# A decoder layer with an expert mixer: second key search moved ahead, expert rows 4 to 7 dotted before the last choice, marks taken off GpSimd, gates routed in one matmul per slot

**Profile.** One profiled execution on the slowest core, in us unless ns is written; L12 is line 12 of the kernel. 1 busy time (PEld: TensorE's weight loads), 2 busy tenths in 40 slices (PEclk: granted clock), 3 DMA queues, 4 the chain that ended last, 5 costly groups with the idle time before them and its releaser, 6 DMA issues. The chain is left out here.

```text
span 310.4 us, 3906 instructions; the slowest of 8 cores (291.4 to 310.4 us)
## 1 busy us (share of the span) xinstructions
PE 206.3 (66%) x1266; PEld 104.0 (33%) x1266; DVE 211.4 (68%) x674; ACT 76.8 (25%) x201; POOL 83.1 (27%) x88
## 2 busy tenths in 40 slices
PE   8999999999524920851199038398587678206674
PEld 4784554666413810230136012162122223002111
DVE  3647745445602999999957899939999998344361
ACT  3345346111003213261611012401011203002123
POOL 1200000001771000673344107252224344602400
PEclk9999999999955965776579859687768987756979
DMA  7999999999999998039329997999999999999930
GB/s 152 301 324 322 339 321 349 339 336 334 309 307 343 344 336 297 1 113 280 149 97 282 327 358 236 301 333 343 346 342 348 340 344 342 347 325 315 327 148 34
DMA packets 16535, 88.70 MB, mean 286 GB/s; under 512 B 2599, under 2 KB 3879, under 8 KB 7420
## 3 DMA queue, kind: packets, MB, share of 16 engines
q0 software_dynamic: 9520, 63.81, 61.6%
q1 hardware_dynamic: 6996, 24.66, 24.4%
HBM read 91.50 MB, written 0.26 MB: 296 GB/s over the span
## 5 line engine op out<-in xcount | busy, mean ns | idle before, releaser
L463 PE MATMUL Q<-ring,w_diag 128*64 128x512 f32 x256 | 77.8, 752 | 63.3 <-ACT w_diag L891 63.3
L463 PEld LDWEIGHTS Q<-ring,w_diag 128*64 128x64 f32 x256 | 20.5, 168 | 107.5 <-ACT w_diag L891 75.4
L1126 POOL DMA_INDIRECT ring<-experts,expert x28 | 28.2, 1008 | 90.5 <-DMA wq<-w_query 57.5
L1126 POOL DMA_INDIRECT ring<-experts,fetched x34 | 33.8, 994 | 47.4 <-PE Q L463 39.0
L1434 DVE CUSTOM_DVE_ANT_0 y_rows<-ring,Q 128x1024 f32<-128x1024 f32 x26 | 31.7, 1218 | 9.1 <-DMA ring<-experts,fetched 8.9
L1434 DVE CUSTOM_DVE_ANT_0 ring<-ring,Q 128x1024 f32<-128x1024 f32 x28 | 32.5, 1216 | 0.0
L891 ACT ACTIVATE acts<-dots,ss 128x4 f32<-128x4 f32 (+2 forms) x16 | 4.8, 297 | 92.9 <-DVE dots L1434 92.9
L1105 POOL TENSOR_TENSOR marks<-oh,mark_no 128x1024 bf16<-128x1024 bf16 (+1 forms) x5 | 12.6, 2529 | 39.2 <-DVE oh L1491 39.2
L463 PE MATMUL Q<-wq,hT 128*64 128x128 f32 x256 | 19.3, 291 | 5.3 <-issue 5.2
L891 ACT ACTIVATE w_diag<-small_t,weight 128x64 f32<-128x64 f32 x64 | 17.0, 337 | 18.0 <-DVE weight L1447 9.2
L1440 DVE CUSTOM_DVE_ANT_0 products<-ring,Q 128x1024 f32<-128x1024 f32 x16 | 19.5, 1217 | 0.6 <-issue 0.6
(11 more groups left out here) (267 smaller groups left out, 309.5 us busy)
## 6 DMA issues: line engine op xcount, KB each, us to landing
wq<-w_query SPq DMA_DIRECT2D x8, 1024.0 KB, 19.3
w_conv<-w_conv SPq DMA_DIRECT2D x12, 512.0 KB, 15.6
x<-x_cols SPq DMA_DIRECT2D x8, 264.0 KB, 7.4
w_out_conv<-w_out SPq DMA_DIRECT2D x2, 1024.0 KB, 21.2
w_out_att<-w_out SPq DMA_DIRECT2D x2, 1024.0 KB, 24.4
w_first_t<-w_first SPq DMA_DIRECT2D x8, 208.0 KB, 7.6
w_uq_t<-w_uq SPq DMA_DIRECT2D x1, 768.0 KB, 12.5
ring<-experts,fetched POOLq DMA_INDIRECT x34, 17.7
```

The costliest lines, as they stand in the source:

```text
L463: return nc.tensor.matmul(out, lhsT, rhs, start=start, stop=stop)
L1126: nc.gpsimd.indirect_dma_start(ring[:, n % SLOTS, :], None, experts_d, bass.IndirectOffsetOnAxis(ap=index, axis=0), bounds_check=NK * NK - ...
```

**Starting point.**

| what | value |
|---|---|
| median of three runs | 314.87 us |
| profiled execution, its own time | 312.26 us |
| its span on the slowest core | 310.4 us |
| spans of cores 0 to 3 | 291.4 to 293.7 us |
| spans of cores 4 to 7 | 304.4 to 310.4 us |
| busy: TensorE, VectorE, ScalarE, GpSimd | 206.3, 211.4, 76.8, 83.1 us |
| DMA | 88.70 MB, of which 63.81 MB are the gathers |

**Computes.**

```python
def peer_ffn(x, w_query, keys1, keys2, u, v):
    q = jnp.einsum('bld,df->blf', x, w_query).reshape(B, L, PEER_HEADS, 2, D_KEY // 2)
    s1 = jnp.einsum('blhd,nd->blhn', q[..., 0, :], keys1)      # 128 keys a side
    s2 = jnp.einsum('blhd,nd->blhn', q[..., 1, :], keys2)
    v1, i1 = lax.top_k(s1, 16)
    v2, i2 = lax.top_k(s2, 16)
    cand = (v1[..., :, None] + v2[..., None, :]).reshape(B, L, PEER_HEADS, 256)
    best, flat = lax.top_k(cand, 16)
    expert = (jnp.take_along_axis(i1, flat // 16, axis=-1) * 128
              + jnp.take_along_axis(i2, flat % 16, axis=-1))
    gate = jax.nn.softmax(best, axis=-1)
    act = jax.nn.gelu(jnp.einsum('bthkd,btd->bthk', u[expert], x))
    return jnp.einsum('bthk,bthkd->btd', gate * act, v[expert])

# h  = [16 meta tokens; x];  h += W_out(concat(norm(MLA attention), norm(gated short conv)))
# h  = h + peer_ffn(rms_norm(h, norm2_g), ...);  y = rms_norm(h, final_g)
```

**Patch.**

`search(1)` follows `search(0)` on TensorE, ahead of the transposes of x and the spreading of the final gain, and ScalarE takes the second query at once. VectorE makes two choices, the marks of rows 28 to 31, dots and weighs rows 0 to 3, then makes the third choice, dots and weighs rows 4 to 7, makes further marks, and only then the last choice. GpSimd no longer makes marks: for the first three blocks (20 rows) ScalarE makes them with one Copy a row, for the last two blocks (16 rows) VectorE does with one `tensor_scalar` a row. GpSimd's wait for the last query weights ahead of row 1 is gone. All cells are read in one go, behind the adds of rows 8 to 11. The gates of the mates are routed with one matmul a slot over 128 partitions (16 in all, from `gate_halves`, in which each half of the partitions has its own columns) where there were two over 64 partitions, and ahead of one group of adds.

```diff
         y_gained, y_sb = y_rows[:, 0:HALF_D], y_rows[:, HALF_D:]
-        own_ids = sb(ctx, "own_ids", [128, 2, MATCHED], mybir.dt.int32)
+        own_ids = sb(ctx, "own_ids", [128, MATCHED], mybir.dt.int32)
...
         key1, key2_bf, key2 = sb(matching, "key1", [128, MATCHED], bf16), sb(matching, "key2_bf", [128, MATCHED], bf16), sb(matching, "key2", [128, MATCHED])
-        mark_no = sb(matching, "mark_no", [128, MATCHED])
         found, other, earlier, skip = (
...
         gate_all, gate_kept = sb(matching, "gate_all", [128, MATCHED]), sb(matching, "gate_kept", [128, MATCHED])
+        gate_halves = sb(matching, "gate_halves", [128, 2, MATCHED])
         is_main = sb(matching, "is_main", [128, MAINS])
...
-        def gate_columns(s):
-            at = MATCHED * (s % (MAINS // 2))
-            return slice(at, at + MATCHED)
+        def routed_gates(s):
+            place, at = s // (MAINS // 4), 2 * MATCHED * (s % (MAINS // 4))
+            return bank(2 + place // 2, place % 2)[:, at:at + 2 * MATCHED]
...
-        keys_marked, marks_numbered, marks_valued = sem("keys_marked"), sem("marks_numbered"), sem("marks_valued")
+        keys_marked, marks_valued = sem("keys_marked"), sem("marks_valued")
         mate_dotted, pair_ready = sem("mate_dotted"), sem("pair_ready")
...
             search(0)
+            search(1)
...
                 for i in blocks:
-                    pe.wait_ge(marks_numbered, i + 1)
                     pe.wait_ge(marks_valued, i + 1)
...
                 for s in range(MAINS):
-                    for half in range(2):
-                        a = 64 * half
-                        last = mm(bank(2 + s // (MAINS // 2), half)[:, gate_columns(s)], mate_rows[a:a + 64, s, :].bitcast(f32), gate_all[a:a + 64, :],
-                                  True, True)
+                    last = mm(routed_gates(s), mate_rows[:, s, :].bitcast(f32), gate_halves[:, :, :].rearrange("p h n -> p (h n)"), True, True)
                 last.then_inc(match_summed, 1)
...
-            search(1)
             search(2)
...
             early = BLOCKS[EARLY][0]
+            add_rows(*GROUPS[1])
             turn_marks(0, early)
...
             turn_marks(early, MATCHED)
-            add_rows(*GROUPS[1])
             sum_marks(range(EARLY, len(BLOCKS)))
-            read_cells(0, 4)
             add_rows(*GROUPS[2])
-            read_cells(4, MATCHED // FOUR)
+            read_cells(0, MATCHED // FOUR)
             for n in range(3, BEFORE - 2):
...
             turn_mates()
+            route_gates()
             add_rows(*GROUPS[BEFORE - 2])
-            route_gates()
             for n in range(BEFORE, BEFORE + PAIRED):
...
                     sc.wait_ge(keys_marked, second_marked(i))
-                    act(marks[:, gs, 1, :], oh2[:, gs, :], ACT.Copy, scale=own_id[:, 0:1]).then_inc(marks_valued, 1)
+                    last = act(marks[:, gs, 1, :], oh2[:, gs, :], ACT.Copy, scale=own_id[:, 0:1])
+                    if i < EARLY:
+                        for g in range(*BLOCKS[i]):
+                            last = act(marks[:, g, 0, :], oh2[:, g, :], ACT.Copy, scale=float(MARK + g))
+                    last.then_inc(marks_valued, 1)
...
             take_query(0)
+            take_query(1)
             sc.wait_ge(final_spread, 1)
             act(final_gain[:, :], bank(3, 0), ACT.Copy).then_inc(final_ready, 1)
-            take_query(1)
             gate_of(0)
+            gate_of(1)
             take_query(2)
-            gate_of(1)
+            gelu_of(0)
+            diag_of(0)
             take_query(3)
             gate_of(2)
-            gelu_of(0)
-            diag_of(0)
+            gelu_of(1)
+            diag_of(1)
             early = BLOCKS[EARLY][0]
...
             value_marks(range(EARLY, len(BLOCKS)))
-            gelu_of(1)
-            diag_of(1)
+            gelu_of(2)
+            diag_of(2)
             copy_held()
-            for n in range(2, BEFORE - 2):
+            for n in range(3, BEFORE - 2):
                 gelu_of(n)
...
                 if k == 1:
-                    nc.gpsimd.iota(own_ids[:, 0, :], [[256, MATCHED]], base=0, channel_multiplier=1).then_inc(counted, 1)
-                    nc.gpsimd.iota(own_ids[:, 1, :], [[1, MATCHED]], base=MARK, channel_multiplier=0).then_inc(counted, 1)
+                    nc.gpsimd.iota(own_ids[:, :], [[256, MATCHED]], base=0, channel_multiplier=1).then_inc(counted, 1)
                 pool.wait_ge(x_loaded[k], 16)
                 nc.gpsimd.tensor_copy(own_x[:, k, :], x[:, k, HALO:OWN]).then_inc(own_kept, 1)
-            def number_marks(blocks):
-
-                for i in blocks:
-                    gs = slice(*BLOCKS[i])
-                    pool.wait_ge(keys_marked, second_marked(i))
-                    nc.gpsimd.tensor_tensor(marks[:, gs, 0, :], oh2[:, gs, :], mark_no[:, gs].unsqueeze(2).broadcast_to([128, gs.stop - gs.start, NK]),
-                                            ALU.mult).then_inc(marks_numbered, 1)
-
             for n in range(ROWS - TAIL):
                 p, j = row_at(n)
-                if n == SLOTS:
-                    number_marks(range(0, EARLY))
-                if n == SLOTS + FOUR:
-                    number_marks(range(EARLY, len(BLOCKS)))
                 if n == FIRST_MATCHED:
...
                     pool.wait_ge(chosen, n // PART + 1)
-                if n == 1:
-
-                    pool.wait_ge(wq_loaded[PAIRS - 1], 32)
                 if n >= SLOTS:
...
-                dve.wait_ge(counted, 4)
+                dve.wait_ge(counted, 3)
                 V.tensor_copy(iota_bf[:, :], iota)
...
                 V.tensor_scalar(tokens_bf[:, :, :], iota[:, 0:TOK].unsqueeze(1).broadcast_to([128, 2, TOK]), 1.0, None, ALU.add)
-                V.tensor_copy(mark_no[:, :], own_ids[:, 1, :])
-                chain(V.tensor_copy(own_id[:, :], own_ids[:, 0, :]))
+                chain(V.tensor_copy(own_id[:, :], own_ids[:, :]))
                 V.tensor_scalar(own_pair[:, :], own_id[:, :], float(2 * 256 * MARK), None, ALU.add)
...
                                     ALU.is_equal).then_inc(keys_marked, 1)
+                    if i >= EARLY:
+                        for g in range(*BLOCKS[i]):
+                            V.tensor_scalar(marks[:, g, 0, :], iota_bf[:, :], key2[:, g:g + 1], float(MARK + g), ALU.is_equal, ALU.mult)
                     V.tensor_tensor(oh1[:, gs, :], iota_bf[:, :].unsqueeze(1).broadcast_to(shape), key1[:, gs].unsqueeze(2).broadcast_to(shape),
...
+                V.memset(gate_halves[:, :, :], 0.0)
                 chain(V.scalar_tensor_tensor(is_main[:, :], other[:, 0:MAINS], float(256 * MATCHED), is_main[:, :], ALU.is_lt, ALU.mult))
...
                     chain(V.tensor_tensor(mate[:, :], other[:, 0:MAINS], is_main[:, :], ALU.mult))
+                for half in range(2):
+                    a = 64 * half
+                    V.tensor_copy(gate_halves[a:a + 64, half, :], gate_all[a:a + 64, :])
                 V.tensor_scalar(mate_part[:, 0, :], mate[:, :], TOK - 1, None, ALU.bitwise_and)
...
                 for s in range(a, b):
-                    routed = Q[2 + s // (MAINS // 2)][:, :].rearrange("p (h n) -> p h n", h=2)[:, :, gate_columns(s)]
                     if s >= PART:
                         dve.wait_ge(match_taken, gates_taken_over(s - PART + 1))
-                    V.scalar_tensor_tensor(halves(picked[:, s % PART, 0:2 * MATCHED]), halves(iota[:, 0:2 * MATCHED]), mate_column[:, s:s + 1], routed,
+                    V.scalar_tensor_tensor(picked[:, s % PART, 0:2 * MATCHED], iota[:, 0:2 * MATCHED], mate_column[:, s:s + 1], routed_gates(s),
                                            ALU.is_equal, ALU.mult, accum_out=mate_gate[:, s:s + 1]).then_inc(match_taken, 1)
...
             choose(1)
-            choose(2)
+            make_numbers()
+            mark_keys(range(0, 1))
             dve.wait_ge(x2_done, 1)
             dot_rows(0)
-            make_numbers()
-            for p in range(3):
+            for p in range(2):
                 gates_of_pair(p)
             weigh(0)
-            mark_keys(range(0, EARLY))
+            choose(2)
+            dot_rows(1)
+            weigh(1)
+            gates_of_pair(2)
+            mark_keys(range(1, EARLY))
             choose(3)
             mark_keys(range(EARLY, len(BLOCKS)))
-            dot_rows(1)
             gates_of_pair(3)
-            weigh(1)
             dot_rows(2)
...
             take_cells()
...
```

**Predicted.** The closing full stretch of gathers was taken as the bound, started by row 26: 15.7 us of waiting goes, less 2.5 for marks and about 2 for cells, leaves some 11; 314.9 less 11 is 304 us, range 299 to 310.

**Effect.** The kernel now needs 4.0% less time.

The changed kernel took 302.48 us (median of four runs, 302.06 to 303.28), the kernel before 314.78 (314.55 to 315.75). The ratio is 0.9601, with a 95% interval of 0.9555 to 0.9647: 12.3 us less. Measured again for the last experiments, on chip 14, it was 305.19 against 316.04 us, 0.9668 (0.9603 to 0.9733). Ratios and intervals rest on fast runs alone and medians on all runs (in a slow run the cores of one half of the chip, 0 to 3 or 4 to 7, show a lower clock and take longer), and the traced run of the kernel before counts as a slow one. The profiled run took 302.37 us, and its slowest core (core 5) spans 300.5 us; before it was core 7.

A forecast was written before the change was run, and what follows sets the result against it.

The forecast's parts named there:

- What bounds the end: The closing full stretch of gathers, DMA engines 0.98 busy from 213 to 297 us; only its start can move.
- the 15.75 us wait: VectorE's second choice waited for scores, behind TensorE's other work and a query copy that ScalarE did 7.88 us late.
- the 15.7 us would go whole: With the second search straight behind the first, scores are there when the first choice ends, near 83 us; 15.7 us goes.
- strongest way to the other side: ScalarE's lateness survives the reordering and holds up a later query, added marks delay the table 4 us: 317 us; slower 0.05.
- GpSimd's marks are off the path: GpSimd's marks were held to be off the path that leads to row 26's gather.
- VectorE's own marks: 16 small mark operations come to VectorE, an estimated 2.5 us more.
- The cells' wait for the adds: The cells now wait for the adds of rows 8 to 11, about 2 us more.
- The early gather of row 18: Issued near 121 us instead of 158, as slots come free earlier; this alone only fills idle DMA time.
- The routing: Fewer routing matmuls on TensorE were held to be off the path to row 26's gather.
- the 11 forecast: Row 26's gather, issued at 186.2 us before, goes out some 11 us earlier and the full stretch behind it shifts whole.

**Why the prediction was right, and where it was not.**

The forecast was 304 us, in a range of 299 to 310, and the changed kernel took 302.48 us, against 314.78 before.

**What bounds the end: right.** The forecast was that the kernel ends with a full stretch of gathers, and that only its start can move. After the change the DMA engines are 0.99 busy from 205 to 287 us (before, 0.98 from 213 to 297). The gather of row 26 is the first whose slot comes free only behind the match, as row 12, which holds the slot, is dotted behind it. From there to the end of the span it is 124.2 us before and 123.7 after, on the slowest cores. Over all the variants it stays between 123.7 and 126.6 us.

**The main cause of the 12.3 us: the second choice ends earlier on cores 4 to 7, on the chain that leads to row 26.** On the mean of these four cores it ends 9.6 us earlier (97.6 against 107.2 us), and row 26 goes out 10.9 us earlier (174.3 against 185.1). On cores 0 to 3 it ended at 92.5 us already before the change and ends at 92.3 after it, and row 26 moved by just 1.2 us; these cores were never the slowest. With the second search alone put back into its old place the kernel took 0.9918 of the time before, where the changed one takes 0.9601 to 0.9668, and row 26 went out at 185.4 us again on cores 4 to 7. All the rest of the change shortens the way from the end of the second choice to row 26 by 1.1 to 1.3 us.

**The step that was misread: what the 15.75 us wait was.** The forecast had the second choice wait behind TensorE's other work and behind a query copy that ScalarE made 7.88 us late. The other work is the same on all cores, and on cores 0 to 3 of the kernel before the choice didn't wait: with the search in its old place its 64 matmuls ran in one piece (78.0 to 81.7 us on core 0), and the choice started at 83.1. On core 7 the first 52 matmuls came in one piece to 81 us, the last 12 took until 89 us, and the second copy came at 97 us. So the wait was instructions that came late, on one half of the chip. Moving the search helped because it no longer falls into that time: its matmuls are done by 77.2 us, and the lateness begins at 80 to 84.

**The step that was mis-sized: that the 15.7 us would go whole.** The scores were there when the first choice ended, as forecast, and on the slowest cores the second choice started 15.9 us earlier. But it then took 16.8 us instead of 9.1, because instructions reached VectorE up to 2.6 us late while GpSimd issued the first 14 gathers: 8.3 us were left of the 15.7. With the gathers of rows 4 to 13 held until the choice was done, it took 9.3 us, and the kernel 301.07 us against 305.19 on the same chip. The forecast named as its strongest way to the other side that ScalarE's delay comes from something that the reordering doesn't remove. The delay did stay: a copy of ScalarE whose data were there at 82.8 us came at 96.9 after the change. But it took only half of the gain, and the 317 us feared did not come.

The Trainium skill's page "Runtime: NRT & Kernel Launch", section "Instruction fetch mechanics", says that the sequencer fetches its next page by its own DMA queue and that the cost is mostly hidden. In this case it isn't clear that it was hidden: the trace shows blocks of two instruction queues landing between 80 and 84 us, and the late instructions follow at 84 to 97. But they are late one by one, not once a block, and the same two queues land a block each on core 0 in that time, where nothing is late. Nor are full DMA engines enough: they were 0.98 to 1.01 busy on all eight cores from 84 to 92 us, and only four were late; and on core 5 after the change they were still 0.98 busy from 100 to 108 us, when VectorE worked 7.8 of 8 us. Which part of the path is slow, and why on one half of the chip alone, was not settled.

**The step that failed: that GpSimd's marks are off the path.** They were on it, through VectorE. Three of VectorE's comparisons took 2.06, 2.91 and 2.92 us before the change, all beside a GpSimd multiply, and each takes 1.22 or 1.23 us after it:

```profile
127.29 2.81 POOL L1105 TENSOR_TENSOR marks<-oh,mark_no 128x1024 bf16<-128x1024 bf16 x1 [1.16 <-DVE oh L1491]
...
127.13 1.21 DVE L1493 TENSOR_TENSOR oh<-iota_bf,key 128x1024 bf16<-128x1024 bf16 x1
128.27 2.91 DVE L1491 TENSOR_TENSOR oh<-iota_bf,key_bf 128x1024 bf16<-128x1024 bf16 x1
```

This is the trace before the change: a multiply from 127.29 to 130.10 us, and a comparison under it that ends at 131.18, again 1.08 us after the multiply. The three give back 4.2 us (0.84, 1.69 and 1.70), more than the new marks on VectorE cost (1.39 and 1.38 us). With the marks alone put back on GpSimd, the way from the end of the second choice to row 26 is 3.0 to 3.7 us longer on the mean of four cores. In the time of the whole kernel, 0.9729 of the one before, this isn't clear of the noise (the changed kernel's 0.9668 reaches to 0.9733). The Trainium skill's page "SBUF — State Buffer", section "SBUF: two separate sides", says that VectorE with two SBUF inputs and a GpSimd instruction that reads SBUF exclude each other for a whole instruction, on a shared pair of ports. The trace agrees in its numbers: the comparison doesn't run at half speed, it waits for the end of the multiply. The comparisons that write `oh1` took 1.21 or 1.22 us before and after, as they started with no multiply under way.

**The smaller terms: small, as forecast, but not all of them nothing.** VectorE's own marks were put at 2.5 us and took 2.8. The cells' wait for the adds was put at 2 us more; VectorE's idle time from the dots to the last cell rose from 6.9 to 7.8 us. The early gather of row 18 was forecast to fill only idle DMA time. It went out 33.1 us earlier; with rows 4 to 7 alone put back behind the marks, row 26 went out 2.8 us later than in the changed kernel, and the time was 0.9758 of the one before, against 0.9601 to 0.9668. So it is worth little, but probably 2 to 3 us and not nothing. The routing was put off the path: with two matmuls a slot again the kernel took 304.03 us, 1.2 less than the changed one on that chip.

**Why 304 was near: partly luck.** Two errors went opposite ways: 7.4 us too much for the second choice (15.7 forecast, 8.3 measured on the slowest cores), and 4.2 us of comparisons not counted. Row 26 moved by 9.4 us from core 7 before to core 5 after, and by 10.9 on the mean of cores 4 to 7, against the 11 forecast; the span of these cores shrank by 11.0 us on the mean, the time by 12.3 in the first measurement and 10.9 on chip 14. The traced run of the kernel before took 312.26 us, 2.5 under its median, so the traces show less than the medians do. How the rest divides was not settled, nor why the single parts, put back one by one, cost more between the second choice and row 26 (some 3 us each for the marks and for rows 4 to 7) than the whole change gained there. Nor was why the kernel with the late search, whose row 26 goes out as before the change, takes 0.8% less time than the kernel before.

**What to carry to other kernels.**

Before a long wait is explained, look at the same stage on a core that isn't slow. Here the second choice waited 15.75 us on one half of the chip and not at all on the other, in the same program, so the order of the work alone did not make it. Follow one late event (here the first gather whose slot comes free behind the match) from variant to variant, on the same cores; if the distance from it to the end stays the same, what moves it is what pays. When an engine's work is moved into the moment in which another engine issues a burst of gathers, price it at what the same work costs there (16.8 us on the slowest core), not at what it costs elsewhere (9.1 us). And before calling a slow engine's work off the path, look on its neighbour for instructions of the same form with two durations (1.22 and 2.91 us here): they can show that the neighbour stands still for it.

**What the runs showed of the hardware that was not expected.**

- While GpSimd issued the first 14 gathers, VectorE, TensorE and ScalarE all got their instructions late on cores 4 to 7, by 1 to 2.6 us at a time on VectorE. On cores 0 to 3 there were no such gaps: from 84 to 92 us of the kernel before, VectorE worked 7.27 to 7.33 us there and 0.00 us on cores 4 to 7, with the DMA engines 0.98 to 1.01 busy on all. A later burst of eight gathers (176.8 to 187.5 us after the change, core 5) left VectorE without such gaps. Holding ten of the gathers made the second choice normal and the third one over 2 us longer on cores 4 to 7. Whether it is the issuing on GpSimd or the number of gathers in flight was not tried.
- One routing matmul over 128 partitions and 72 columns a slot took TensorE longer than two over 64 and 36:

```profile
189.39 7.10 PE L463 MATMUL Q<-gate_halves,mate_rows 128*128 128x72 f32 x32 [3.09 <-ACT mate_rows L886]
```

This is TensorE's timeline after the change. With two matmuls a slot, 64 records took 3.97 us before the change at a granted clock of 1.00, and 4.44 us in the variant at 0.78. Most of the difference is the clock: from 189 to 197 us after the change it was 0.50, the lower level of 1.2 GHz, after a stretch in which TensorE had worked 3.2 of 8 us at 0.88. Half of 7.10 us, an estimate for the higher level, is 3.6 us, so by itself the merged form would be about as long as the other.
